# The experts' down product as three half-precision products, with its weights through the staging ring

## The edit

The down weights lose their own buffers. An expert's weights are now six pieces, and piece n of the stream goes into buffer n modulo 4 of the same ring. The low halves of a piece must be made before the piece four places later may be loaded. Pieces 4 and 5 are split like the others. The transposed hidden tile is split as well: its high half by ScalarE in the copy that was there, its low half by a new VectorE operation. The down product is made of 24 half-precision products per full tile instead of 8 single-precision ones, and the copy of y takes out the scale of the weights.

```diff
-PIECES = 4
+PIECES = 6
+RING = 4
...
-            def load_down(e, s):
-                sp.dma_start(wD[s].rearrange("p (k n) -> p k n", n=D),
-                             wd_flat[bass.ds(e * FF, FF), :].rearrange("(k p) n -> p k n", p=P)).then_inc(down_in[s], 16)
+            def load_piece(e, q, p):
+                r = (q * PIECES + p) % RING
+                if p < 4:
+                    src = (wg_flat, wu_flat)[p // 2][bass.ds(e * D + (p % 2) * (D // 2), D // 2), :]
+                else:
+                    src = wd_flat[bass.ds(e * FF + (p - 4) * (FF // 2), FF // 2), :]
+                sp.dma_start(stage[r].rearrange("p (k n) -> p k n", n=FF if p < 4 else D), src.rearrange("(k p) n -> p k n", p=P))\
+                  .then_inc(piece_in[r], 16)
...
-            def load_expert(e, s, wait):
+            def load_expert(e, q):
                 for p in range(PIECES):
-                    low_made(sp, e - 1, p)
+                    sp.wait_ge(plo_ok, e * PIECES + (p - RING + 1))
                     sp.nop(nofuse=True)
-                    load_piece(e, p)
-                if wait:
-                    done = sp.value_load(etab[0:1, bass.ds(e - 1, 1)], min_val=1, max_val=MH - NE)
-                    sp.wait_ge(y_ps, done)
-                    sp.nop(nofuse=True)
-                load_down(e, s)
+                    load_piece(e, q, p)
...
                 high_rows(t + 1)
-                split(1)
-                split(2)
-                split(3)
+                for p in range(1, PIECES):
+                    split(p)
                 act.wait_ge(y_ps, t + 1)
                 act.wait_ge(yrow_out, t * 32 + 32)
-                A(yM[:, 0:2 * w], banks[:, 512 * 5:512 * 5 + 2 * w], ACT.Copy).then_inc(y_cp, 1)
+                A(yM[:, 0:2 * w], banks[:, 512 * 5:512 * 5 + 2 * w], ACT.Copy, scale=1.0 / WS).then_inc(y_cp, 1)
...
+                    for j in range(2):
+                        c = slice(2 * j * P, (2 * j + 2) * P)
+                        dve.wait_ge(hidT_ok, t * 2 + (j + 1))
+                        v.tensor_tensor(hidTl[:, c], bank(4 + 3 * j)[:, c], hidTh[:, c], ALU.subtract).then_inc(hidTl_ok, 1)
                 low_rows(t + 1)
-                split(1)
-                split(2)
-                split(3)
+                for p in range(1, PIECES):
+                    split(p)
...
-                pe.wait_ge(down_in[s], down_count)
+                low_made(pe, e, 5)
                 pe.wait_ge(y_cp, t + 1)
                 for j in range(2):
                     pe.wait_ge(hidT_ok, t * 2 + (j + 1))
                     for h in range(2):
                         for k in range(2 * j, 2 * j + 2):
-                            last = mm(bank(5 + h), hidT[:, k * P:(k + 1) * P], wD[s][:, k * D + h * 512:k * D + h * 512 + 512],
-                                      start=(k == 0), stop=(k == 3))
+                            for w in (w_hi, w_lo):
+                                mm(bank(5 + h), hidTh[:, k * P:(k + 1) * P], w[s][2][:, k * D + h * 512:k * D + h * 512 + 512],
+                                   start=(k == 0 and w is w_hi), stop=False)
+                for j in range(2):
+                    pe.wait_ge(hidTl_ok, t * 2 + (j + 1))
+                    for h in range(2):
+                        for k in range(2 * j, 2 * j + 2):
+                            last = mm(bank(5 + h), hidTl[:, k * P:(k + 1) * P], w_hi[s][2][:, k * D + h * 512:k * D + h * 512 + 512],
+                                      start=False, stop=(k == 3))
```

More of the change, by code:

```diff
@@ L415, in build @@
         m0 = A_MOE
-        w_hi, w_lo, wD = [], [], []
+        w_hi, w_lo = [], []
         for s in range(2):
             for parts in (w_hi, w_lo):
[L419 to L423, removed]
+                parts.append([V(m0 + i * PIECE, PIECE).bitcast(F16) for i in range(3)])
+                m0 += 3 * PIECE
+        sg, hid = V(m0, FF), V(m0 + FF, FF)
+        hidTh, hidTl = (V(m0 + 2 * FF + i * FF // 2, FF // 2).bitcast(F16) for i in range(2))
         assert m0 + 3 * FF <= A_STAGE
@@ L472, in build @@
         zero_ok = sem("zero_ok"); st_zero = sem("st_zero"); st_out = sem("st_out")
-        gi_in = sem("gi_in"); xg_in = sem("xg_in"); piece_in = [sem(f"piece_in{r}") for r in range(4)]; down_in = [sem(f"down_in{r}") for r in range(2)]
+        gi_in = sem("gi_in"); xg_in = sem("xg_in"); piece_in = [sem(f"piece_in{r}") for r in range(4)]; hidTl_ok = sem("hidTl_ok")
         phi_ok = sem("phi_ok"); plo_ok = sem("plo_ok")
@@ L671, in _ @@
             for p in range(3):
-                load_piece(0, p)
+                load_piece(0, 0, p)
             sp.dma_start(fng, final_norm_g.rearrange("(a n) -> a n", a=1).partition_broadcast(P)).then_inc(vec_in, 16)
@@ L676, in _ @@
             sp.wait_ge(st_zero, 16)
-            load_down(0, 0)
             stage_end(sp, 4)
-            load_piece(0, 3)
-            def load_expert(e, s, wait):
+            load_piece(0, 0, 3)
+            for p in range(RING, PIECES):
+                sp.wait_ge(plo_ok, p - RING + 1)
+                load_piece(0, 0, p)
+            def load_expert(e, q):
                 for p in range(PIECES):
-                    low_made(sp, e - 1, p)
+                    sp.wait_ge(plo_ok, e * PIECES + (p - RING + 1))
                     sp.nop(nofuse=True)
-                    load_piece(e, p)
-                if wait:
-                    done = sp.value_load(etab[0:1, bass.ds(e - 1, 1)], min_val=1, max_val=MH - NE)
-                    sp.wait_ge(y_ps, done)
-                    sp.nop(nofuse=True)
-                load_down(e, s)
-            load_expert(1, 1, False)
-            sp.wait_ge(route_ok, 1)
+                    load_piece(e, q, p)
+            load_expert(1, 1)
             with sp.Fori(1, NE // 2) as i:
-                load_expert(i * 2, 0, True)
-                load_expert(i * 2 + 1, 1, True)
+                load_expert(i * 2, 0)
+                load_expert(i * 2 + 1, 1)
             stage_end(sp, 5)
@@ L1032, in _, with split_piece @@
                         gates(b)
-            def split_piece(e, s, p):
-                act.wait_ge(piece_in[p], e * 16 + 16)
-                A(w_hi[s][p // 2][:, (p % 2) * PIECE:(p % 2 + 1) * PIECE], stage[p], ACT.Copy, scale=WS).then_inc(phi_ok, 1)
+            def split_piece(i, s, p):
+                n = s * PIECES + p
+                act.wait_ge(piece_in[n % RING], i * (32 * PIECES // RING) + (n // RING * 16 + 16))
+                A(w_hi[s][p // 2][:, (p % 2) * PIECE:(p % 2 + 1) * PIECE], stage[n % RING], ACT.Copy, scale=WS).then_inc(phi_ok, 1)
             for p in range(3):
@@ L1040, in _ @@
             stage_end(act, 4)
-            split_piece(0, 0, 3)
+            for p in range(3, PIECES):
+                split_piece(0, 0, p)
             nc.scalar.sem_inc(y_cp, 1)
@@ L1060, in tile @@
                     act.wait_ge(hidT_ps, t * 2 + 4)
-                    A(hidT[:, 0:w], bank(4, w), ACT.Copy).then_inc(hidT_ok, 2)
+                    A(hidTh[:, 0:w], bank(4, w), ACT.Copy).then_inc(hidT_ok, 2)
                 else:
@@ L1064, in tile @@
                         act.wait_ge(hidT_ps, t * 2 + (j + 3))
-                        A(hidT[:, 2 * j * P:(2 * j + 2) * P], bank(4 + 3 * j)[:, 2 * j * P:(2 * j + 2) * P], ACT.Copy).then_inc(hidT_ok, 1)
+                        A(hidTh[:, 2 * j * P:(2 * j + 2) * P], bank(4 + 3 * j)[:, 2 * j * P:(2 * j + 2) * P], ACT.Copy).then_inc(hidT_ok, 1)
                 high_rows(t + 1)
-                split(1)
-                split(2)
-                split(3)
+                for p in range(1, PIECES):
+                    split(p)
                 act.wait_ge(y_ps, t + 1)
                 act.wait_ge(yrow_out, t * 32 + 32)
-                A(yM[:, 0:2 * w], banks[:, 512 * 5:512 * 5 + 2 * w], ACT.Copy).then_inc(y_cp, 1)
+                A(yM[:, 0:2 * w], banks[:, 512 * 5:512 * 5 + 2 * w], ACT.Copy, scale=1.0 / WS).then_inc(y_cp, 1)
                 act.wait_ge(y_cp, t + 2)
@@ L1076, in tile, with expert @@
                     act.dma_start(slot_rows[bass.ds(u * HR, HR if half else P), FF * j:FF * j + FF], src).then_inc(yrow_out, 16)
-            def expert(e, s, last):
+            def expert(i, s, last):
+                e = i * 2 + s
                 start, end = spans(act, e)
-                tile(start, start + e, (lambda p: None) if last else (lambda p: split_piece(e + 1, 1 - s, p)), False)
+                tile(start, start + e, (lambda p: None) if last else (lambda p: split_piece(i + s, 1 - s, p)), False)
                 with act.If(end - start - 1):
@@ L1085, in _ @@
             with act.Fori(0, NE // 2 - 1) as i:
[L1086 to L1089, removed]
+                expert(i, 0, False)
+                expert(i, 1, False)
+            expert(NE // 2 - 1, 0, False)
+            expert(NE // 2 - 1, 1, True)
             act.wait_ge(yrow_out, act.value_load(etab[0:1, NE:NE + 1], min_val=NE, max_val=MH - NE) * 32 + 32)
@@ L1517, in split_piece @@
```

(34 more changed lines are left out.)

## What the kernel has to compute

```python
hid = jax.nn.silu(jnp.einsum('nd,edf->nef', x, wg)) * jnp.einsum('nd,edf->nef', x, wu)
y = jnp.einsum('nef,efd->nd', hid * gate[:, :, None], wd)
```

## Baseline

| what | before |
|---|---|
| median of the timed runs | 1364.57 us |
| the profiled execution's own time | 1368.63 us |
| its span | 1367.0 us |
| TensorE (PE) busy | 1092.3 us, 80% |
| VectorE (DVE) busy | 576.1 us, 42% |
| ScalarE (ACT) busy | 492.3 us, 36% |
| moved by DMA | 231.42 MB, mean 169 GB/s |
| mean granted TensorE clock | 0.881 of full speed |

### One profiled run, no edit

One profiled execution on the slowest core, in us unless ns is written; L12 is line 12 of the kernel. 1 busy time (PEld: TensorE's weight loads), 2 busy tenths in 40 slices (PEclk: granted clock), 3 DMA queues, 4 the chain that ended last, 5 costly groups with the idle time before them and its releaser, 6 DMA issues.

```text
span 1367.0 us, 19228 instructions
## 1 busy us (share of the span) xinstructions
PE 1092.3 (80%) x7177; PEld 608.6 (45%) x7178; DVE 576.1 (42%) x984; ACT 492.3 (36%) x824; POOL 123.5 (9%) x118
## 2 busy tenths in 40 slices
PE   4599849848999999999346999329999999999900
PEld 1255426534655555565213444214455554555400
DVE  1644233333232333323615665725544454445357
ACT  1433133124243333333112322325554564454334
POOL 0000000000000000000701001410001000010032
PEclk9799969858999999999657999659999999999965
DMA  9865210019121221106781212667988988979255
GB/s 335 294 225 188 52 47 0 1 45 329 31 77 42 62 64 40 49 13 170 203 245 25 76 68 71 185 247 257 383 292 277 357 303 285 355 253 335 103 200 187
DMA packets 128409, 231.42 MB, mean 169 GB/s; under 512 B 10491, under 2 KB 49176, under 8 KB 128183
## 3 DMA queue, kind: packets, MB, share of 16 engines
q1 hardware_dynamic: 114280, 195.01, 42.8%
q0 software_dynamic: 7168, 21.06, 4.6%
q10 hardware_dynamic: 6896, 14.45, 2.7%
HBM read 196.62 MB, written 33.87 MB: 169 GB/s over the span
## 4 chain that ended last, share of the span: by engine, by line
PE 35%; DVE 5%; DMA 5%; ACT 2%; issue 2%; SPq 1%; POOL 1%; POOLq 0%; DVEq 0%; ACTq 0%
PE banks L2051 8%; PE banks L1937 5%; PE banks L2015 4%; PE banks L2017 4%; PE banks L2016 4%; PE banks L2061 3%; PE banks L2074 2%; DMA arena<-in_w_o_dram 1%; DMA arena<-slot_rows,ids 1%; PE banks L2022 1%; PE banks L1973 1%; PE banks L2028 1%; POOL slot_token L746 1%; DVE arena L1373 1%; DMA arena<-h_rows,gidx 1%
## 5 line engine op out<-in xcount | busy, mean ns | idle before, releaser
L1518 DVE SCALAR_TENSOR_TENSOR arena<-arena 128x2048 f16<-128x2048 f32 x64 | 143.8, 2288 | 103.4 <-ACT arena L1037 103.4
L1656 PE MATMUL banks<-arena 128*128 128x384 f16 (+4 forms) x536 | 176.6, 329 | 1.4 <-DVE arena L1165 1.4
L1657 PE MATMUL banks<-arena 128*128 128x384 f16 (+4 forms) x536 | 176.1, 329 | 0.0
L1658 PE MATMUL banks<-arena 128*128 128x384 f16 (+4 forms) x536 | 176.0, 328 | 0.0
L1037 ACT ACTIVATE arena<-arena 128x2048 f16<-128x2048 f32 x64 | 118.9, 1911 | 47.8 <-issue 23.2
L2051 PE MATMUL banks<-arena 128*128 128x512 f32 x256 | 113.7, 597 | 0.0
L2015 PE MATMUL banks<-arena 128*128 128x512 f16 x256 | 97.9, 383 | 2.6 <-DVE arena L1546 2.6
L2016 PE MATMUL banks<-arena 128*128 128x512 f16 x256 | 97.9, 382 | 0.0
L2017 PE MATMUL banks<-arena 128*128 128x512 f16 x256 | 97.8, 382 | 0.0
L1937 PE MATMUL banks<-arena 128*128 128x512 f16 x384 | 90.5, 399 | 0.0
L942 ACT ACTIVATE arena<-arena 128x128 f32<-128x128 f32 (+7 forms) x96 | 53.5, 558 | 78.6 <-DVE arena L1295 78.5
(11 more groups left out here) (341 smaller groups left out, 1627.0 us busy)
## 6 DMA issues: line engine op xcount, KB each, us to landing
arena<-in_moe_w_gate_dram SPq DMA_DIRECT2D x32, 1024.0 KB, 6.3
arena<-in_moe_w_up_dram SPq DMA_DIRECT2D x32, 1024.0 KB, 9.0
arena<-in_moe_w_down_dram SPq DMA_DIRECT2D x16, 2048.0 KB, 12.5
arena<-in_w_ada_dram SPq DMA_DIRECT2D x12, 2048.0 KB, 12.0
arena<-in_w_in_dram SPq DMA_DIRECT2D x18, 512.0 KB, 5.8
slot_rows<-arena SPq DMA_DIRECT2D x2, 4096.0 KB, 20.8
slot_rows<-arena ACTq DMA_DIRECT2D x32, 256.0 KB, 7.3
out_dram<-arena SPq DMA_DIRECT2D x15, 512.0 KB, 3.3
```

What stands on the lines that cost most here:

```text
L1518: v.scalar_tensor_tensor(out=w_lo[s][p // 2][:, part], in0=stage[p], scalar=WS, in1=w_hi[s][p // 2][:, part], op0=ALU.mult, op1=ALU.subtra ...
L1656: mm(out, hTh[:, k, tok], wh(k), start=(first and k == ks[0]), stop=False)
L1657: mm(out, hTh[:, k, tok], wl(k), start=False, stop=False)
L1658: done = mm(out, hTl[:, k, tok], wh(k), start=False, stop=(last and k == ks[-1]))
```

## Forecast, written ahead of the run

TensorE paced the expert stage; ScalarE's program order and a wait for piece 5 were to lengthen its cycles. Nine times 5 and seven times 3 us, less the last expert, gave 60 us; with some taken off, 1415 us, range 1382 to 1445.

## Timing with the edit

New time over old: 1.0381, so slower.

The kernel after took 1418.48 us, the median of four runs (1415.48 to 1420.64), against 1365.59 us before (median of four as well) on the same chip: a ratio of 1.0381, 95% interval 1.0353 to 1.041. It is 53 us slower.

What follows compares the result with a forecast made beforehand.

Steps and rivals of the forecast that it cites:

- The gain of the products: Down product on TensorE: 24 half-precision products take 5.2 us instead of 6.9 per full tile, some 30 us gained in all.
- ScalarE's program order: ScalarE between hidden tile's copy and next Silu: 3.7 us more splitting against 1.7 us slack, cycle 19.15 to 21.2 us.
- The wait in the ring: Piece 5 loads only after piece 1 is split; ScalarE waits 3.1 us, cycle about 24.3 us, plus 5 us.
- The sum: Expert stage: nine times 5 us and seven times 3, less the last expert, give 60 us, with some taken off.
- pieces that land sooner: Loads in the expert stage: some of the 60 us taken off for earlier landing, no size given.
- the half-precision products are the cost: Rival in the experiments: TensorE's half-precision products themselves cause the added time; no size or chance given.
- the DMA can't move the weights fast enough: Rival in the experiments: DMA throughput for the expert stage's weights causes the added time; no size or chance given.

## Looking back

### Why the prediction was right

**The outcome and its main cause.** The kernel became 53 us slower. The shorter down product did bring its gain: with the products alone (down weights neither loaded nor split in the loop) the kernel took 1339.6 us, 28 us less than before. The main cause is what stands against it: the down pieces' splitting on ScalarE and VectorE and their loads through the four shared buffers both lie between one hidden tile and the next, and together they cost 80 us (ratios 0.9795 and 1.0381). Neither of the two is the main cause by itself. Full splits without the loads put 46.5 us on top of the products alone (1386.2 us); the loads with hardly any splitting (16 of a piece's 2048 columns) put 58.5 us on top (ratio 1.0223). Either costs less beside the other, 21.6 us for the splitting and 33.5 us for the loads, so the loads weigh some 12 us more in either order. The clearest sign in the trace is TensorE's wait for the hidden rows: 3.9 us in the whole stage before, 61.3 us after.

**The gain of the products.** The prediction priced it at 1.7 us per full tile and some 30 us in all, from the spacing of the starts (0.215 us and 0.43 us) and not from the mean durations, whose ends overlap. It held: 28 us. In the run with the products alone the cycle to a half tile was 12.6 us against 14.3, the 1.7 us, and the one from a half tile 14.8 to 15.1 against 15.7. The cycles between full tiles gained 0.5 to 1.6 us, the least where ScalarE had its two table loads to do.

**ScalarE's program order.** The prediction set 3.7 us of new splitting against 1.7 us of slack and forecast a cycle of 21.2 us instead of 19.15 in experts without a half tile. With the full splits and no down loads to wait for, that cycle took 21.3 us. A chain of one engine's instructions in program order, with its slack read off at each idle time, gave the time to 0.1 us here. But the slack was read in one cycle, one with two table loads in it, and taken for all: the four cycles of this kind took 21.1 to 21.4 us, three without the loads 19.6 to 19.8 us.

**The wait in the ring.** Forecast: piece 5, the last of an expert's six, may be loaded only once VectorE has finished the low half of piece 1, so ScalarE wants it 3.1 us before it lands (3.3 us by the prediction's own times, 1059.5 less 1056.2), which makes the cycle 24.3 us. Measured: a wait of 2.14 us and a cycle of 24.0 us. The mechanism is the one in the trace: VectorE ends that low half at 1070.0 and the piece is there 5.2 us later, at 1075.2. The load of a down piece took 4.9 us to land, not the 6.3 us that the gate pieces had taken. The forecast cycle was closer than the wait, so part of the cycle's growth lies elsewhere: some 0.4 us in ScalarE's idle time behind the issue of the stores (3.44 us against 3.07), and some 0.4 us between the Silu and the next copy (1.5 us where the prediction reckoned with 1.1), where the hidden rows now come right behind VectorE's low half of the next expert's piece 0, 0.3 us after the Silu. Over the whole stage ScalarE's waits for down pieces add up to nearly what the loads cost: 59.1 us of waits with hardly any splitting, where the loads cost 58.5 us, and 29.3 us in the kernel after, where they cost 33.5.

**The sum.** The prediction took plus 5 us for each of nine experts without a half tile and plus 3 for each of seven with one. Of the eight cycles between full tiles, only four cost nearly 5 us (23.5 to 24.3 us); three took 21.7 to 22.3 us, and one, behind which nothing is split any more, was 0.7 us shorter than before. The four have two ACT_TABLE_LOADs of 1.28 us between the y copy and the Silu, which the others lack; the same four stood apart in the kernel without the down loads. No run leaves the table loads out, so this is read from the traces and not tested. Before the change TensorE's work covered them: every cycle took 19.15 us with or without them. The experts with a half tile cost 4.0 us each instead of 3. So 26 us and 28 us, where the prediction had 45 and 21, less something for the last expert: two errors of opposite sign. The prediction then took some 10 us off its 60 for pieces that land sooner. They did, but it had no row that priced this. That the forecast of 1415 us came within 4 us of 1418.5 is in part luck; the total agrees better than its terms.

**What the prediction left out.** It had no term for TensorE's clock, and it took VectorE into account only as what frees a buffer, not as a limit of its own. TensorE's waits let the granted clock fall: over the stretch from 925 to 1280 us its mean was 1.00 before and 0.91 after. It costs time where TensorE's work is again on the path, in the half tile's down product and what follows: behind 4.3 us of idleness 24 products took 4.74 us, at a granted clock of 0.50 and in their second half 0.64. When sixteen unused products filled the gap the clock was 1.00 and they took 2.78 us, and the cycles behind the half tiles gave back 9.7 us in sum. The Trainium skill, "TensorE: Matmul & The Clock Gate", section "What's actually happening", says that an idle array is gated to 1.2 GHz and activity releases it; this trace agrees, with 0.50 and 1.00 as the two levels. VectorE is the second limit: five low halves last 11.1 us, and with the wait for piece 5 taken away by a fifth buffer the hidden rows of the half tiles started right behind them, so the kernel gained only some 8 us (ratio 1.0324). That buffer's order of loads also brought 14.8 us of new waits for gate pieces, so the two are not told apart.

**The rivals.** That the half-precision products are the cost is refuted by the run with the products alone. That the DMA can't move the weights fast enough is not shown and not fully excluded. The kernel before moved the same 6 MB per expert in cycles of 19.15 us, and in the kernel after the DMA is nearly idle in places (48 GB/s from 1055 to 1060 us) because no buffer is free: the next load is issued at 1060.92, right behind the low half that ends at 1060.7. But with four or five buffers the bursts between run at over 400 GB/s, as they did before (409), and with hardly any splitting and five buffers ScalarE still waited 44.4 us for gate pieces. How the 33.5 us of the ring divide between the wait for a free buffer and the traffic of bursts stays open; a kernel with more than five buffers was not tried. One more wait is new: ScalarE copies a half tile's output only once the store of the full tile's output has landed, 26.5 us in six places where there was none. Where looked at, it is off the path, since TensorE's own products ran without a gap from 1047.8 to 1063.4 meanwhile. Two of the seven cycles behind a half tile also have the table loads, and with the gap filled they stayed at 16.3 and 16.7 us where the others fell to 14.8 to 15.0; this wait may count there, and no run isolates it.

### What to carry to other kernels

When TensorE paces a stage, work taken off it is paid for by the engines that prepare its operands. List their instructions between two fixed events in program order and read their slack before trusting the gain: here 1.7 us of slack stood against 3.7 us of new work per expert. Read it in more than one pass of the loop, since the passes differed by 1.5 us. Where two costs lie on one chain, measure each alone and each beside the other: the splitting cost 46.6 us alone and 21.6 us beside the loads, and one order of steps would have named the wrong cause. A ring that now carries every operand has less landing space than separate buffers had (here 4 MB against 8 MB), and a load that waits for a piece of the same burst brings its landing time into the chain. Check the second engine behind the first as well, since a wait removed from one may only uncover the other.

### What the runs showed of the hardware that was not expected

- A wait can cost more than its length. After 4.3 us of idleness the granted clock was 0.50, and the half tile's 24 products took 4.74 us instead of 2.78. Sixteen unused products in the gap kept it at 1.00. They brought back some 7 us of 1418, not the 15 us expected, since in some places they outlasted the wait.
- Single-precision products 512 columns wide and 128 rows deep started every 0.43 us per record, two records for each (16 records in 7.02 us), against 0.215 us for one half-precision product. So three half-precision products cost 0.65 us where one in single precision cost 0.86.
- The two ACT_TABLE_LOADs between a Copy and a Silu, 1.28 us each, were invisible while TensorE paced the stage and separate cycles of 21.7 to 22.3 us from cycles of 23.5 to 24.3 us after. The traces have them once per pass of the loop over two experts, always in the first of the two, and not for the two experts behind the loop. The Trainium skill, "ScalarE: Activation LUTs", section "What ACT_TABLE_LOAD costs", gives 1283 ns for one load; the traces have 1.28 us. It adds about 1380 ns of drain for a switch, which these rows don't show: the Silu starts 1.30 us after its load does.
